# Recurrence chain's evictions placed ahead of the wide walk's work, and XT masked straight from its bank

**Trace summary.** The page is one execution under the profiler, slowest core; times in us unless marked ns, Lnnn a source line. Parts: engine busy times, 40 slices in busy tenths (PEclk is TensorE's granted clock), DMA queues, the critical chain, the costliest instruction groups (busy, mean ns, idle before and its releaser), DMA issues.

```text
span 3862.7 us, 45334 instructions
## 1 busy us (share of the span) xinstructions
PE 3750.9 (97%) x18532; PEld 2993.8 (78%) x18532; DVE 1888.5 (49%) x3373; ACT 1364.8 (35%) x2514; POOL 350.2 (9%) x363
## 2 busy tenths in 40 slices
PE   8999999999998999999999998999999999999999
PEld 6888878666786888878766786877888777787887
DVE  5453554333556453544333667556944445544432
ACT  4232332333325332332333433332243444443322
POOL 2211112000121211112000240000000000000000
PEclk9999999999999999999999999999999999999999
DMA  4111111111222111111111223533333332234433
GB/s 149 55 55 55 55 45 65 66 60 49 77 93 74 55 55 55 55 55 55 66 57 53 73 91 115 142 108 115 114 120 119 138 104 104 88 128 144 138 134 115
DMA packets 89743, 337.50 MB, mean 87 GB/s; under 512 B 25664, under 2 KB 26048, under 8 KB 57920
## 3 DMA queue, kind: packets, MB, share of 16 engines
q1 hardware_dynamic: 89536, 334.61, 25.9%
HBM read 303.12 MB, written 31.46 MB: 87 GB/s over the span
## 4 chain that ended last, share of the span: by engine, by line
PE 87%; DVE 9%; ACT 3%; issue 1%; DMA 1%; SPq 0%; ACTq 0%; DVEq 0%
PE bank L151 85%; DVE weights_lo L159 2%; PE bank L154 2%; DVE BP L159 1%; DVE Z L159 1%; DVE mix L159 1%; ACT weights_hi L192 1%; DMA ld_bc<-in_bc 0%; ACT L192 0%; DVE xlo L159 0%; DVE diff L159 0%; ACT wide_tmp L192 0%; ACT carried L192 0%; DVE tmp_p L159 0%; DVE carried L159 0%
## 5 line engine op out<-in xcount | busy, mean ns | idle before, releaser
L151 PE MATMUL bank<-xhi,weights_hi 128*128 128x512 f32 x3072 | 1281.2, 417 | 42.3 <-DVE xlo L159 21.2
L159 DVE TENSOR_TENSOR weights_lo<-weights,weights_hi 128x512 fp32r<-128x512 f32 x976 | 694.6, 715 | 1128.5 <-ACT weights_hi L192 1124.3
L151 PE MATMUL bank<-xhi,weights_lo 128*128 128x512 f32 x3072 | 1206.7, 393 | 0.0
L151 PE MATMUL bank<-xlo,weights_hi 128*128 128x512 f32 x3072 | 1203.3, 392 | 0.0
L192 ACT ACTIVATE weights_hi<-weights 128x512 fp32r<-128x512 f32 x976 | 609.8, 627 | 1053.2 <-PE bank L151 1049.9
L151 PEld LDWEIGHTS bank<-xhi,weights_hi 128*128 128x128 f32 x3072 | 583.1, 190 | 172.9 <-issue 48.6
L151 PEld LDWEIGHTS bank<-xhi,weights_lo 128*128 128x128 f32 x3072 | 579.3, 189 | 128.3
L151 PEld LDWEIGHTS bank<-xlo,weights_hi 128*128 128x128 f32 x3072 | 582.8, 190 | 102.0 <-issue 6.3
L151 PEld LDWEIGHTS bank<-mix 128*128 128x128 f32 x1792 | 232.7, 191 | 40.6 <-ACT mix L192 14.5
L151 PE MATMUL bank<-mix 128*128 128x128 f32 x1792 | 237.5, 275 | 14.9 <-ACT mix L192 10.4
L151 PE MATMUL bank<-mix_hi,weights_hi 128*128 128x512 f32 x512 | 206.4, 403 | 8.6 <-DVE mix_lo L159 7.2
(11 more groups left out here) (399 smaller groups left out, 4118.3 us busy)
## 6 DMA issues: line engine op xcount, KB each, us to landing
weights<-in_wide SPq DMA_DIRECT2D x244, 1024.0 KB, 4.9
blocks<-in_narrow SPq DMA_DIRECT2D x20, 512.0 KB, 3.8
spill<-cos SPq DMA_DIRECT2D x36, 256.0 KB, 2.0
spill<-sin SPq DMA_DIRECT2D x36, 256.0 KB, 2.0
head<-spill SPq DMA_DIRECT2D x32, 256.0 KB, 3.7
gate<-spill SPq DMA_DIRECT2D x32, 256.0 KB, 2.7
x_scratch<-mix SPq DMA_DIRECT2D x16, 256.0 KB, 5.6
ld_bc<-in_bc SPq DMA_DIRECT2D x16, 256.0 KB, 5.1
```

Of the source, the lines that this page charges most:

```text
L151: return Nothing() if self.e is None else self.e.matmul(o, lhsT, rhs, start=start, stop=stop)
L159: return Nothing() if self.e is None else self.e.tensor_tensor(o, a, b, op)
```

**Timings so far.**

| what | value |
|---|---|
| median of 3 executions | 3864.25 us (3864.15 to 3864.36) |
| profiled execution, time | 3864.22 us |
| profiled execution, span | 3862.7 us |
| TensorE matmul busy | 3750.9 us, 97% |
| VectorE busy | 1888.5 us, 49% |
| ScalarE busy | 1364.8 us, 35% |
| GpSimd busy | 350.2 us, 9% |
| chain of waits, TensorE's share | 87% |
| mean granted TensorE clock | 0.991 of full speed |

**Computes.**

```python
def step(state, inp):                      # RWKV-7, 8 heads of 64, 512 positions
    r_t, w_t, k_t, v_t, a_t, b_t = inp
    sa = jnp.einsum('bhvk,bhk->bhv', state, a_t)
    state = (state * w_t[:, :, None, :] + sa[..., None] * b_t[:, :, None, :]
             + v_t[..., None] * k_t[:, :, None, :])
    return state, jnp.einsum('bhvk,bhk->bhv', state, r_t)
...
mix = jnp.concatenate([y_conv, y_mla, y_rwkv], axis=-1)
x = _layer_norm(DEEPNORM_ALPHA * x + mix @ w_out[l], ln_g[l], ln_b[l])
```

**Change tried.** Four edits. In the recurrence VectorE masks XT straight from the bank of LT with the first level's mask, and the separate LT copy and GpSimd's multiplication go. On VectorE the evictions of XT, X, AV, A and G stand one `weave` earlier than before in the order of the program, and on ScalarE those of Z, W and U; the number of `weave` calls of each engine stays 21 in a unit. The first four copies to mhi move from the start of the output projection to ahead of the meeting point in front of it.

```diff
--- before.py
+++ after.py
@@ -1028,7 +1028,6 @@
                     weave(Q, 2)
                     m3 = [P, HC, P]
                     Q.wait_ge(VR.after("LT", *u))
-                    Q.tt(XT, LT, bc(level1T, m3, 1), MUL).then_inc(*GR.step())
                     Q.wait_ge(GR.last())
                     Q.tt(XT, XT, bc(ident, m3, 1), ADD).then_inc(*GR.step("XT1", *u))
                     for m in LEVELS:
@@ -1355,35 +1354,37 @@
                 V.tt(mix[:, 10 + j % 2, :], side.of("bonus", l, j), vv, MUL).then_inc(*VR.step("bonus", l, j))
             V.cp(btok, bank("btok")).then_inc(*VR.step("btok", *u))
             V.wait_ge(GR.after("masks", l))
+            V.tt(XT, bank("LT"), bc(level1T, m3, 1), MUL).then_inc(*VR.step("LT", *u))
             weave(V)
-            V.tt(LT, bank("LT"), bc(strictT, m3, 1), MUL).then_inc(*VR.step("LT", *u))
             V.tt(Lm, bank("L"), bc(strict, m3, 1), MUL).then_inc(*VR.step("L", *u))
             V.tt(AK, bank("AK"), bc(strictT, m3, 1), MUL).then_inc(*VR.step("AK", *u))
             V.tt(RB, bank("RB", C), bc(inclT, [P, HC, C], 1), MUL).then_inc(*VR.step("RB", *u))
-            weave(V)
             V.tt(RK, bank("RK", C), bc(inclT, [P, HC, C], 1), MUL).then_inc(*VR.step("RK", *u))
             V.wait_ge(VR.after("L", *u))
             V.tt(X, Lm, bc(level[1], m3, 1), MUL).then_inc(*VR.step())
             V.wait_ge(VR.last())
             V.tt(X, X, bc(ident, m3, 1), ADD).then_inc(*VR.step("X", *u, 1))
+            weave(V)
             for m in LEVELS:
-                weave(V, 2)
+                weave(V)
                 V.wait_ge(PR.after("XT", *u, m))
                 if m > 2:
                     V.wait_ge(VR.after("XT", *u, m // 2))
                 V.tt(XT, XT, side.of("XT", *u, m).rearrange("p (a b) -> p a b", b=P), ADD).then_inc(*VR.step("XT", *u, m))
+                weave(V)
                 if m < 32:
-                    weave(V)
                     V.wait_ge(PR.after("X", *u, m))
                     V.wait_ge(VR.after("X", *u, m // 2))
                     V.tt(X, X, side.of("X", *u, m).rearrange("p (a b) -> p a b", b=P), ADD).then_inc(*VR.step("X", *u, m))
-            weave(V, 2)
+                    weave(V)
+            weave(V)
             V.cp(AV, bank("AV")).then_inc(*VR.step("AV", *u))
             weave(V, 2)
             V.tt(Am, bank("A"), bc(ident, m3, 1), ADD).then_inc(*VR.step("A", *u))
             weave(V)
             rch = rr.rearrange("p (a b) -> p a b", b=C)
             V.tt(GT, bank("G", C), rch[:, half * HC:half * HC + HC, :], ADD).then_inc(*VR.step("G", *u))
+            weave(V)
             if half == 0:
                 blocks_vector(V, l, j, 1)
             for c in range(HC * half, HC * half + HC):
@@ -1500,16 +1501,14 @@
                 E.act(o, bank(name), ACT.Copy).then_inc(*SR.step(name, *u))
             weave(E, 2)
             for m in LEVELS:
-                weave(E)
                 E.act(ZT, bank("Z", m), ACT.Copy).then_inc(*SR.step("Z", *u, m))
-                weave(E, 2 if m < 32 else 1)
-            weave(E)
+                weave(E, 3 if m < 32 else 2)
             E.act(Wt, bank("W"), ACT.Copy).then_inc(*SR.step("W", *u))
             weave(E, 2)
             E.act(U_rw, bank("U"), ACT.Copy).then_inc(*SR.step("U", *u))
             if half == 0:
                 blocks_scalar(E, l, j, 1)
-            weave(E, 2)
+            weave(E, 3)
             for c in range(HC * half, HC * half + HC):
                 if c < NC - 1:
                     E.wait_ge(PR.after("state", l, j, c))
@@ -1799,6 +1798,9 @@
                             finish(i - 1)
                     finish(QT - 1)
                     until(E, "mg", l, h)
+            for k in range(GRAIN):
+                E.wait_ge(VR.after("conv", l, k))
+                E.act(mhi[:, k, :], mix[:, k, :], ACT.Copy).then_inc(*SR.step("mix_high", l, k))
             SR.note("all", "mla", l)
             meet(E, "mla", l)
 
@@ -1846,7 +1848,8 @@
         def out_scalar(E, l):
             E.walk.open("out", l, KT - 1)
             for k in range(KT):
-                E.act(mhi[:, k, :], mix[:, k, :], ACT.Copy).then_inc(*SR.step("mix_high", l, k))
+                if k >= GRAIN:
+                    E.act(mhi[:, k, :], mix[:, k, :], ACT.Copy).then_inc(*SR.step("mix_high", l, k))
                 if k % GRAIN == GRAIN - 1 and k < KT - 1:
                     weave(E, 2)
             E.act(small_root, cols[:, 0:1], ACT.Square).then_inc(*SR.step())
```

**Outcome.** The edit saved 0.97% of the run time.

| what | before | after |
|---|---|---|
| median | 3864.31 us (4 executions, 3864.15 to 3864.62) | 3825.93 us (4 executions, 3822.94 to 3832.36) |
| ratio of the times, 95% interval | | 0.9903 (0.9886 to 0.992) |
| profiled execution, time | 3864.22 us | 3826.20 us |
| profiled execution, span | 3862.7 us | 3824.7 us |
| mean granted TensorE clock in it | 0.991 | 0.994 |

The account below looks back on a forecast made before the run. TensorE was taken to set the time in the recurrence, with only its idle time to be won. The sum was 3864.25 - 17 - 1 = about 3846 us; predicted 3847 us, range 3840 to 3857.

Parts of the forecast that it names:

- the term for the chain's waits: In the recurrence, evictions put ahead of wide work would save about 17 us of TensorE's 22.2 us of listed waits.
- The moved copies: At the output projection's entry, VectorE's subtraction could start 0.4 us earlier in each of two layers, about 1 us.
- XT from the bank: In the recurrence, it takes one multiplication from GpSimd, adds none to VectorE; no TensorE wait names GpSimd, so 0 us.
- The other side: TensorE waits for weights_lo, 0.7 us for each of 80 levels: 56 - 18 us, 3902 us; given little, slower 0.03.

**Why the prediction had the way right and the size wrong.**

**The main cause.** The gain is the waits of TensorE for the recurrence chain's evictions, which ScalarE and VectorE made only after the wide work (splits of weights and evictions for the large products) that stood in front of them. When the profiled executions before and after are compared product by product of TensorE, 31.0 of their 38.2 us fall around its waits; with the recurrence changed and the copies to mhi left where they were the same 31.0 us went, and the kernel took 3828.95 us against 3865.12. ScalarE's order alone gave 17.9 us and VectorE's alone 19.1 us; their sum of 37.0 meets the 36.2 us of both together. That mechanism was forecast rightly.

**The step that failed** is the term for the chain's waits, "about 17 us", where 31.0 us went around the waits and about 36 us with the recurrence as a whole. The mechanism was right and the term too small, by three things:

- *Which waits go.* The forecast took the 22.2 us listed for ScalarE's mix, VectorE's tokens and VectorE's mix and struck about 5 off for waits of another kind. Only 2.1 us of them stayed. Besides, 2.0 us of waits for VectorE's states and 2.4 us listed under "issue" went. The two under "issue" went with ScalarE's order alone and stayed with VectorE's alone, so they hung on ScalarE's order too, which the list could not name. With 0.6 us at the entry of the output projection that makes 25.1 us of idle time; other waits grew by 0.3 us, so that TensorE's idle time as a whole fell by 24.8.
- *What a wait costs.* The forecast counted the idle time that is shown. One wait of 1.18 us cost 1.45 us by the distance between the starts of the chain's batches (eight products of 128x128 each), as the last product before it and the batch behind it are counted longer. Around the waits 5.9 us more went than the idle time, 0.27 us for each of the 22 waits that left the list.
- *The clock.* The forecast has no term for it. In the profiled pair 7.1 us of the gain fall at or beside stretches of half clock, which add up to 67.9 us before and 47.5 after; the mean granted clock rose from 0.991 to 0.994. This part varies: four executions of the changed kernel took 3832.36 us at a clock of 0.992, 3826.20 at 0.994, 3825.65 at 0.993 and 3822.94 at 0.995, while 32 executions of the kernel before stay at 0.991 to 0.992. The Trainium skill, "TensorE: Matmul & The Clock Gate" (Part 1, What's actually happening), says that the gate has only two levels and that the number of products at the low one varies between runs of the same kernel; the traces agree, with stretches at 1.00 and 0.50 only and the scatter just given. That the gain there is no mere chance is seen over all kernels: of 16 executions with the new order on one engine or both, 7 had a mean clock of 0.993 or more; of 62 with the old order, 2 had. How fewer waits raise it, and how many us that is worth in the median, is not shown: with the copies left where they were the gain was 36.2 us in the median at clocks of 0.991 to 0.993, and in the profiled execution 32.6 us, of which 0.4 by the clock.

**The moved copies, "about 1 us".** The wait at the entry went from 7.2 to 6.6 us in both layers together, and alone the move gave 3865.72 us against 3865.12, no difference that can be seen. In the timeline after, ScalarE's copies (mix_hi) still end last, behind VectorE's product (mix), and VectorE's subtraction (mix_lo) waits for them:

```profile
958.19 2.18 ACT L192 ACTIVATE mix_hi<-mix 128x512 fp32r<-128x512 f32 x4
...
959.12 0.69 DVE L159 TENSOR_TENSOR mix<-mix,bank 128x512 f32<-128x512 f32 x1
960.47 2.50 DVE L159 TENSOR_TENSOR mix_lo<-mix,mix_hi 128x512 fp32r<-128x512 f32 x4 [0.66 <-ACT mix_hi L192]
```

The copies end at 960.37 and VectorE's product at 959.81. Before, the subtraction started 1.16 us behind that product, now 0.66 us. The idea that this half microsecond had also kept the clock up at the entry, worth 7 to 8 us, is refuted by the 3865.72 us. The clock of the profiled executions shows no hand of the copies either: with the copies moved alone it was 0.83 behind the first entry and 1.00 behind the second, and with everything changed but the copies it was 0.83 and 1.00 too.

**XT from the bank, "I count 0".** Right within the noise: with this edit alone the kernel took 3862.99 us against 3865.80, ratio 0.9994 (0.9985 to 1.0004), and only 0.7 us of TensorE's waits went.

**The other side**, that the weights' splits (weights_lo, made by VectorE) would now be held back behind evictions and cost 38 us, did not come: TensorE's waits for weights_lo are 21.9 us after and 21.6 before.

**What to carry to other kernels.**

Where engines run fixed programs and two streams of work share them, put what the fullest engine's next product needs in front of work that has slack, here the splits and wide evictions. Count the waits that such an order makes from the trace, and price each at the distance between two undisturbed batches, not at the idle time printed: here 1.45 us for 1.18. A wait that the list puts under "issue" may be of the same kind, as two of 1.2 us were here. Copies moved ahead of a meeting point gain at most what they lay behind the other engines' work: here 0.50 us in the first layer, and they still ended 0.56 us behind VectorE's product.

**What the hardware showed that was not expected.**

One wait of TensorE cost 0.27 us more than the idle time that the trace shows, in the example read from the batches' starts (3.62 + 2.39 us for two steps of 2.28) and as a mean over 22 waits (5.9 us, or 0.25 us with the borders of a wait drawn otherwise). And the amount of low clock differs between executions of one kernel with the same instructions: over ten executions with the copies moved the times ran from 3859.71 us at a mean clock of 0.993 to 3867.20 at 0.991.
